# Expert-choice top-k on two halves of the sample, and the prompt's route placed among expert 0's products

## The chip, the cores and the metric

The kernel runs on one core of a Trainium2 chip. The metric is the device time of one execution in microseconds; three runs of the kernel before took 1348.23, 1349.64 and 1349.87 us, median 1349.64. Five engines work side by side, each through its own list of instructions in order, and they meet only at semaphores: TensorE (PE, matrix products and transposes), VectorE (DVE), ScalarE (ACT), GpSimd (POOL) and SyncE (SP), which here does nothing but issue the large DMA loads.

## The reference, cut to what matters

640 tokens of width 1024 (512 of a sample, 128 of a prompt) go through one layer: modulated RMSNorm, a mixer, a gated residual, then a mixture of 16 experts in which each expert picks its tokens.

```
h2    = rmsnorm(x, norm2_w) * (1 + scale2) + shift2
probs = softmax(h2 @ router_w)                     # per token, 16 experts
gates, idx = top_k(probs.T, 2 * N / 16)            # per expert: 64 of 512 sample tokens, 16 of 128 prompt tokens
xe    = h2[idx]
h     = silu(xe @ w1) * (xe @ w3)                  # 1024 -> 2048
ye    = (h @ w2) * gates
x     = x + gate2 * (zeros.at[idx].add(ye))
y     = rmsnorm(x, final_norm_w)
```

Sample and prompt are routed apart, each among its own tokens. Everything is in float32.

## The kernel before, in words

The work is in two large stages. The first (the trunk, to about 340 us) makes the adaLN vectors, the input projection, the linear attention and the gating, and the output projection, for five tiles of 128 tokens: tiles 0 to 3 are the sample, tile 4 (`ST`) is the prompt. The second runs the experts: expert 0 written out, 1 to 14 in a hardware loop, 15 written out. An expert is 192 up products and 96 down products of 512 columns on 32 stationary columns, four of them side by side in the four column groups of TensorE; a float32 product is two records in the trace. Its slots are three parts of 32: parts 0 and 1 are the sample's 64 rows, part 2 is the prompt's 16.

**Weights.** An expert's weights are 12 chunks of 2 MB: m = 0 to 7 are w1 and w3 by turns over four steps `k2` of two `kt` each, m = 8 to 11 are w2. They go through a ring of six slots. SP issues load m as soon as the slot's last content has been read (`wait_expert_chunk_read`): for the ring's second turn that is the semaphore `w13_read`, raised after the last up product of a chunk. For expert 0, loads 0 to 2 are issued at 302.6 us; load 3 waits until the slot of the output weights' first half is free; after load 3, SP waits for `gathered` (L623) and then issues loads 4 and 5.

**The order in between.** PSUM has eight banks. A planner (`job_numbers`, with banks given by hand in `PLACED`) counts the jobs of each bank in the order in which TensorE fills them; `filled` and `stored` semaphores hold each job behind the one before it in its bank. The order of work on each engine is the order in which it is written. On TensorE, after the attention:
- `pS` (L1174): four transposes bring the probabilities of the sample to 16 partitions (experts) by 512 tokens.
- `mix_out(ST, 0)` and `mix_out(ST, 1)` (L1080): the output projection of the prompt.
- `ada_product(11)` (L775): the last adaLN product, half ahead of and half behind a wait for the sample's top-k; at that wait `slotsS` (L1182) transposes the list of chosen tokens.
- `gate2_product(0)` (L987, L988), a spare product (`spare_products`, L1060: a product whose result nobody reads), `route_turn(ST)` (L1094: eight transposes of the prompt tile), another spare product, `route_parts(ST)` (L1106), eight transposes of the gathered sample rows (`XS`, L1195), `route_sum(ST)` (L1116).
- Expert 0 (L1233). It first runs its products for parts 0 and 1 alone over `k2` 0 and 1 and puts small work behind single `kt` steps of it by the table `behind`: the prompt's probabilities, all slot lists, `gate2_product(1)`, the prompt's rows. Then a second pass over `k2` 0 and 1 does part 2, and releases the chunks; from `k2` 2 on all three parts run together. The down products (L1249, L1260) follow.

On VectorE the sample's top-k (`top_round`, L1976) is eight rounds of MAX8 (L1982, the eight largest), FIND_INDEX8 (L1983) and MATCH_REPLACE8 (L1987, takes them out), each waiting for the one before. After it come the copy of the slots, then for the prompt: `store_route(ST)`, `x1_mean(ST)`, `store_logit_parts(ST)`, then `sample_rows()` (scale and shift of the first half of the gathered rows), the logits, softmax and two rounds of top-k on 128 columns.

On GpSimd: gate and residual sum of the prompt for both halves (L711, L714, L720), with the indirect gather of the sample's 64 rows (L717) ahead of the last sum; then `save_rows(ST)` writes the tile and its normalised rows (`xn_dram`), and after that write and the slot lists comes the gather of the prompt's rows (L725) and of expert 1's (L696).

ScalarE copies the output products and adaLN rows, squares and scales the prompt tile, and does the exponentials.

## Time and profile before

| | |
|---|---|
| median of three runs | 1349.64 us |
| profiled execution | 1349.42 us |
| its span, first to last instruction | 1347.6 us |
| TensorE busy | 1331.6 us, 99% of the span |
| mean granted clock of TensorE | 0.995 |
| VectorE, ScalarE, GpSimd busy | 444.6, 167.0, 110.0 us |
| mean DMA traffic | 349 GB/s; 419 to 431 GB/s in most slices of the experts' stage |

The span is what the views of the trace cover; the execution takes 1.8 us more around it. A row "start, us, engine, line, operation, out<-in, shape, count" is a run of like instructions, with the idle time ahead of it and what ended that in brackets. A granted clock of 1.00 is 2.4 GHz, 0.50 is 1.2 GHz. Ends of matmuls are modelled, so from a run of products the reader takes the distance between starts.

### The profile page before, as it was taken

The page shows a single profiled execution, that of the slowest core. Times are in us where ns is not written, and L with a number is a line of the kernel's source. Part 1 is how long each engine was busy: PE and PEld are TensorE (multiplying, and loading weights), DVE is VectorE, ACT ScalarE, POOL GpSimd, SP SyncE. Part 2 cuts the span into 40 slices and gives each one's busy share as a digit, 9 for nine tenths or more (in the row PEclk, how much of TensorE's full clock was granted, in tenths as well). Part 3 has the DMA queues.
Part 4 walks back from the last instruction along what each step waited for, and adds up shares of the span by engine and source line. Part 5 has one row for each costly group of instructions (what it writes and reads, how often), then busy time and mean ns, then how long its engine had stood idle before and what let it go on. Part 6 is the DMA issues. An engine that isn't in the chain of part 4 may idle for free.

```text
span 1347.6 us, 24014 instructions
## 1 busy us (share of the span) xinstructions
PE 1331.6 (99%) x10681; PEld 471.4 (35%) x10681; DVE 444.6 (33%) x801; ACT 167.0 (12%) x272; POOL 110.0 (8%) x115
## 2 busy tenths in 40 slices
PE   8999999998999999999999999999999999999997
PEld 3544545554333333333333333333333333333332
DVE  3189876646221213031221212140312212121405
ACT  3443514222300000000000000000000000000002
POOL 0300000111200001010100000010101000000000
PEclk8999999999999999999999999999999999999999
DMA  9733730218699999999999999999999999999995
GB/s 315 248 125 133 250 116 26 87 63 343 233 427 416 426 419 426 420 423 424 415 431 416 427 419 426 420 426 420 419 426 414 429 417 426 418 422 419 428 408 232
DMA packets 64225, 470.86 MB, mean 349 GB/s; under 512 B 5560, under 2 KB 17669, under 8 KB 39615
## 3 DMA queue, kind: packets, MB, share of 16 engines
q1 hardware_dynamic: 57184, 451.56, 81.0%
q0 software_dynamic: 6192, 18.44, 4.5%
q8 instruction: 25, 0.41, 0.1%
q10 hardware_dynamic: 814, 0.37, 0.1%
q14 instruction: 10, 0.07, 0.0%
HBM read 456.98 MB, written 13.37 MB: 349 GB/s over the span
## 4 chain that ended last, share of the span: by engine, by line
PE 95%; DVE 3%; ACT 1%; issue 1%; POOL 0%; POOLq 0%; DVEq 0%
PE psum L1233 49%; PE psum L1249 15%; PE psum L832 10%; PE psum L1260 8%; PE psum L1080 4%; PE psum L874 2%; PE psum L775 1%; PE psum L839 1%; PE psum L919 1%; DVE both L1983 0%; DVE feat L2099 0%; DVE both L1982 0%; ACT feat L1599 0%; PE psum L1014 0%; PE psum L1009 0%
## 5 line engine op out<-in xcount | busy, mean ns | idle before, releaser
L1233 PE MATMUL psum<-ring,both 128*32 128x512 f32 x6144 | 663.8, 592 | 0.3 <-issue 0.3
L1233 PEld LDWEIGHTS psum<-ring,both 128*32 128x32 f32 x6144 | 199.5, 110 | 457.6 <-issue 457.4
L2139 DVE TENSOR_TENSOR both<-both,psum 128x512 f32<-128x512 f32 x48 | 50.5, 1053 | 557.0 <-PE psum L1233 557.0
L1249 PE MATMUL psum<-ring,both 128*32 128x512 f32 x2048 | 231.1, 592 | 0.0
L1587 ACT ACTIVATE both<-psum 128x512 f32<-128x512 f32 x48 | 28.7, 598 | 929.6 <-PE psum L1233 929.6
L832 PE MATMUL psum<-ring,feat 128*128 128x512 f32 x320 | 139.1, 593 | 0.0
L1249 PEld LDWEIGHTS psum<-ring,both 128*32 128x32 f32 x2048 | 66.6, 110 | 153.2 <-issue 153.2
L1260 PE MATMUL psum<-ring,both 128*32 128x512 f32 x1024 | 118.3, 592 | 0.0
L696 POOL DMA_INDIRECT both<-xn_dram,both x45 | 49.6, 1102 | 583.5 <-DVE both L2150 574.1
L832 PEld LDWEIGHTS psum<-ring,feat 128*128 128x128 f32 x320 | 60.2, 190 | 74.0 <-issue 73.8
L2169 DVE SCALAR_TENSOR_TENSOR both<-psum,both 64x512 f32<-64x512 f32 x32 | 24.0, 749 | 174.8 <-PE psum L1260 174.6
L1080 PE MATMUL psum<-ring,both 128*128 128x512 f32 x160 | 70.5, 594 | 0.0
L1260 PEld LDWEIGHTS psum<-ring,both 128*32 128x32 f32 x1024 | 33.3, 110 | 76.6 <-issue 76.0
L1673 DVE SCALAR_TENSOR_TENSOR both<-ring,silu_c,both 128x512 f32<-128x512 f32 x88 | 58.8, 745 | 0.0
L738 POOL DMA_INDIRECT acc_dram<-both x15 | 22.0, 1469 | 267.1 <-DVE both L2184 267.1
L1080 PEld LDWEIGHTS psum<-ring,both 128*128 128x128 f32 x160 | 29.7, 190 | 34.3 <-issue 34.3
L2143 DVE STREAM_TRANSPOSE both<-both 128x512 f32<-128x512 f32 x48 | 34.1, 711 | 1.7
L874 PE MATMUL psum<-feat,ring 128*128 128x512 f32 x64 | 29.1, 597 | 0.0
L2150 DVE STREAM_TRANSPOSE both<-both 128x256 f32<-128x256 f32 x45 | 25.2, 613 | 0.0
L2184 DVE SCALAR_TENSOR_TENSOR both<-psum,both 64x512 f32<-64x512 f32 x30 | 22.5, 749 | 7.7 <-PE psum L1249 7.5
L2175 DVE TENSOR_TENSOR both<-both 32x512 f32<-32x512 f32 x32 | 21.9, 683 | 0.8
L685 POOL TENSOR_TENSOR ring<-ring 128x512 f32<-128x512 f32 x5 | 6.4, 1273 | 172.9 <-DVE ring L1829 172.7
(303 smaller groups left out, 589.1 us busy)
## 6 DMA issues: line engine op xcount, KB each, us to landing
ring<-in_exp_w_dram SPq DMA_DIRECT2D x192, 2048.0 KB, 14.7
ring<-in_ada_w_dram SPq DMA_DIRECT2D x8, 2048.0 KB, 7.8
ring<-in_w_in_dram SPq DMA_DIRECT2D x4, 2048.0 KB, 15.2
ring<-in_ada_w_dram SPq DMA_DIRECT2D x6, 1024.0 KB, 12.6
ring<-in_w_out_dram SPq DMA_DIRECT2D x2, 2048.0 KB, 12.7
acc_dram<-x POOLq DMA_DIRECT2D x5, 512.0 KB, 3.0
xn_dram<-feat POOLq DMA_DIRECT2D x5, 512.0 KB, 2.9
x<-acc_dram SPq DMA_DIRECT2D x5, 512.0 KB, 15.4
```

What stands on the lines that cost most here:

```text
L696: pool.indirect_dma_start(out=xq[:, part, :], out_offset=None, in_=xn2_dram.rearrange("t (a n) -> (t a) n", a=4), in_offset=bass.IndirectO ...
L832: mm = nc.tensor.matmul(bank(n), hT[:, kt, t * P:(t + 1) * P], w[:, kt, :], start=(kt == 0), stop=(kt == KT - 1))
L874: return nc.tensor.matmul(bank(JOB["qkS", m]), w[:, kt, m * P:(m + 1) * P], hT[:, kt, 0:SAMPLE], start=(kt == 0), stop=(kt == KT - 1))
L1080: mm = nc.tensor.matmul(bank(n), mixT[:, t % 2, kt, :], w[:, kt, :], start=(kt == 0), stop=(kt == KT - 1))
L1233: mm = nc.tensor.matmul(role_bank(role)[f4 * PART:(f4 + 1) * PART, :], xe[:, kt, part * PART:(part + 1) * PART], w[:, kt % 2, f4 * 512:(f4 ...
L1249: mm = nc.tensor.matmul(role_bank("Y_A")[at:at + PART, :], h[:, c, part * PART:(part + 1) * PART], w[:, f, half * 512:(half + 1) * 512], s ...
L1260: mm = nc.tensor.matmul(role_bank("Y_B")[at:at + PART, :], h[:, c, 2 * PART:PADDED], w[:, f + odd, half * 512:(half + 1) * 512], start=(c ...
L1587: role_stored(nc.scalar.activation(silu_h[:, r % 2, :], role_bank(role), ACT.Silu), role)
L1673: ins = nc.vector.scalar_tensor_tensor(sums[:, w, :], rows[:, kt, :], scale, sums[:, w, :], ALU.mult, ALU.add)
L2139: role_stored(nc.vector.tensor_tensor(h_rows[:, part, :].rearrange("p (c a) -> p a c", a=PART), silu_h[:, part % 2, :].rearrange("p (a c) ...
L2143: nc.vector.transpose(h[:, :, part * PART:(part + 1) * PART], h_rows[:, part, :].rearrange("p (c a) -> p c a", a=PART))\
L2150: ins = nc.vector.transpose(xe[:, :, part * PART:(part + 1) * PART], xq[:, part, :].rearrange("p (i k) -> p k i", k=KT))
```

## The change

- `pS` is made by two transposes of 48 columns each: tiles t and t + 2 land together, on partitions 0 to 15 and 32 to 47. `top_round` then works on 48 partitions by 256 columns (tokens 0 to 255 for an expert on the lower rows, 256 to 511 on partitions 32 to 47; the rows between hold other tiles' values and are not used). Eight rounds give the 64 largest of each half, sorted down.
- A merge follows: the upper half's list is read backwards and compared place by place with the lower one's; where the lower value is at least as large its index is taken, else the upper index plus 256. That set is the 64 largest of all 512. The values are merged by a maximum.
- On TensorE the transpose `slotsS` moves behind `kt` 4 of `mix_out(ST, 1)`, `ada_product(11)` runs in one piece, one spare product stays, then come the gathered sample rows, then `route_turn(ST)`, then expert 0.
- `route_parts(ST)`, `route_sum(ST)` and `gate2_product(0)` go into the table `behind`. Expert 0's first pass for parts 0 and 1 covers `k2` 0, 1 and 2; the second pass for part 2 covers the same three.
- On GpSimd the second half's gate goes behind the gather. On VectorE `sample_rows()` goes ahead of `store_route(ST)`.
- SP waits, after load 4 of expert 0, for the write of all normalised rows (`xn2_saved`) before it issues load 5.
- Banks and job order follow; the remaining edits name partitions 0 to 15 of the lists where the whole was meant.

```diff
--- before.py
+++ after.py
@@ -100,7 +100,7 @@
 SUMMED = range(4, 10)
 
 PLACED = {("adaR", 10): 6, ("mT", ST, 0): 7, ("mT", ST, 1): 3, ("pS",): 2, ("out", ST, 0): 0, ("out", ST, 1): 1, ("adaR", 11): 3,
-          ("slotsS",): 7, ("g2", 0): 7, ("hT", ST, 0): 5, ("hT", ST, 1): 6, ("lgT", ST): 4, ("XS", 0): 3, ("XS", 1): 6, ("logit", ST): 5,
+          ("slotsS",): 7, ("g2", 0): 7, ("hT", ST, 0): 5, ("hT", ST, 1): 4, ("lgT", ST): 7, ("XS", 0): 2, ("XS", 1): 6, ("logit", ST): 5,
           ("pP",): 5, ("slots",): 5, ("g2", 1): 7, ("XP",): 6}
 
 
@@ -132,8 +132,8 @@
         if t >= 3:
             names += [("lgT", t - 3)]
     names += [("adaR", 10), ("hT", ST - 1, 0), ("hT", ST - 1, 1), ("logit", ST - 2), ("lgT", ST - 1), ("logit", ST - 1)]
-    names += [("mT", ST, 0), ("mT", ST, 1), ("pS",), ("out", ST, 0), ("out", ST, 1), ("adaR", 11), ("slotsS",), ("g2", 0)]
-    names += [("hT", ST, 0), ("hT", ST, 1), ("lgT", ST), ("XS", 0), ("XS", 1), ("logit", ST)]
+    names += [("mT", ST, 0), ("mT", ST, 1), ("pS",), ("out", ST, 0), ("slotsS",), ("out", ST, 1), ("adaR", 11)]
+    names += [("XS", 0), ("XS", 1), ("hT", ST, 0), ("hT", ST, 1), ("lgT", ST), ("logit", ST), ("g2", 0)]
     names += [("pP",), ("slots",), ("g2", 1), ("XP",)]
     numbers, in_bank, turn = {}, [0] * BANKS, 4
     for name in names:
@@ -277,9 +277,12 @@
         zeros = both[:, 14848:15360]
         wsT = both[:, 14848:15360].rearrange("p (g n) -> p g n", g=GROUPS)
         sgu_w = both[:, 15360:15872]
-        top_work = both[0:EXPERTS, 10240:10880]
-        top_at = both[0:EXPERTS, 10880:10976].bitcast(U32)
-        top_val = both[0:EXPERTS, 10976:11072]
+        half_rows = slice(PART, PART + EXPERTS)
+        top_work = both[0:PART + EXPERTS, 10240:10496]
+        top_work_p = both[0:EXPERTS, 10496:10624]
+        top_at = both[0:PART + EXPERTS, 10880:10976].bitcast(U32)
+        top_val = both[0:PART + EXPERTS, 10976:11072]
+        half_val, half_at, first_at, half_mask = (both[0:EXPERTS, 10624 + CAP_S * i:10624 + CAP_S * (i + 1)] for i in range(4))
         top_rows = both[0:EXPERTS, 11072:12224].rearrange("p (i n) -> p i n", i=9)
         quarter_at = both[0:EXPERTS, 12224:12228].rearrange("p (a n) -> p a n", a=4)
         assert 12228 <= 10240 + 512 * ST
@@ -622,6 +625,8 @@
                 load_expert_chunk(m, 0)
                 if m == 3:
                     sp.wait_ge(gathered, 16)
+                if m == 4:
+                    sp.wait_ge(xn2_saved, 16 * TILES)
             for m in range(RING, EXPERT_LOADS):
                 wait_expert_chunk_read(sp, m - RING, 0)
                 load_expert_chunk(m, 0)
@@ -706,16 +711,19 @@
             wait_filled(pool, JOB["o", ST])
             nc.gpsimd.memset(xe[:, :, SLOTS:PADDED], 0.0).then_inc(xe_zeroed, 1)
             cols = [slice(half * 512, (half + 1) * 512) for half in range(2)]
-            for half in range(2):
+            def prompt_gate(half):
+
                 wait_stored(pool, JOB["out", ST, half])
                 nc.gpsimd.tensor_tensor(out_tmp[:, half, :], out_tmp[:, half, :], gate1_rows[:, 1, cols[half]], ALU.mult).then_inc(residual_step, 1)
-                if half == 0:
-                    pool.wait_ge(residual_step, 1)
-                    nc.gpsimd.tensor_tensor(x[:, ST, cols[0]], x[:, ST, cols[0]], out_tmp[:, 0, :], ALU.add).then_inc(residual_step, 1)
+
+            prompt_gate(0)
+            pool.wait_ge(residual_step, 1)
+            nc.gpsimd.tensor_tensor(x[:, ST, cols[0]], x[:, ST, cols[0]], out_tmp[:, 0, :], ALU.add).then_inc(residual_step, 1)
             pool.wait_ge(xn2_saved, 16 * ST)
             wait_stored(pool, JOB["slotsS",])
             pool.indirect_dma_start(out=xe_rows[0:CAP_S, :], out_offset=None, in_=xn2_dram[0:SAMPLE, :],
                                     in_offset=bass.IndirectOffsetOnAxis(ap=slot_first_s[0:CAP_S, 0:1], axis=0)).then_inc(gathered, 16)
+            prompt_gate(1)
             pool.wait_ge(residual_step, 3)
             nc.gpsimd.tensor_tensor(x[:, ST, cols[1]], x[:, ST, cols[1]], out_tmp[:, 1, :], ALU.add).then_inc(x1_ready, 1)
             save_rows(ST)
@@ -1078,6 +1086,8 @@
                 wait_bank_free(pe, n)
                 for kt in range(KT):
                     mm = nc.tensor.matmul(bank(n), mixT[:, t % 2, kt, :], w[:, kt, :], start=(kt == 0), stop=(kt == KT - 1))
+                    if behind is not None and kt == behind[0]:
+                        behind[1]()
                 filled(mm, n)
 
             def by_row(rows):
@@ -1170,22 +1180,22 @@
             pe.wait_ge(probs_ready, 1)
             n = JOB["pS",]
             wait_bank_free(pe, n)
-            for t in range(ST):
-                mm = nc.tensor.transpose(bank(n)[0:EXPERTS, t * P:(t + 1) * P], probs[:, t, 0:EXPERTS], ident)
+            for t in range(2):
+                three = probs[:, t:t + 3, :].rearrange("p t e -> p (t e)")
+                mm = nc.tensor.transpose(bank(n)[0:PART + EXPERTS, t * P:(t + 1) * P], three, ident)
             filled(mm, n)
+
+            def sample_slots():
+
+                pe.wait_ge(top_rows_ready, 1)
+                n = JOB["slotsS",]
+                wait_bank_free(pe, n)
+                filled(nc.tensor.transpose(bank(n)[:, 0:EXPERTS], top_rows[:, 0, :], ident[0:EXPERTS, 0:EXPERTS]), n)
+
             mix_out(ST, 0)
-            mix_out(ST, 1)
-            ada_product(11, range(0, 1))
-            pe.wait_ge(top_rows_ready, 1)
-            n = JOB["slotsS",]
-            wait_bank_free(pe, n)
-            filled(nc.tensor.transpose(bank(n)[:, 0:EXPERTS], top_rows[:, 0, :], ident[0:EXPERTS, 0:EXPERTS]), n)
-            ada_product(11, range(1, 2))
-            gate2_product(0)
+            mix_out(ST, 1, (4, sample_slots))
+            ada_product(11)
             spare_products("lgT", (ST,), 1)
-            route_turn(ST)
-            spare_products("lgT", (ST,), 1)
-            route_parts(ST)
             pe.wait_ge(gathered, 16)
             for half in range(2):
                 n = JOB["XS", half]
@@ -1195,7 +1205,7 @@
                     mm = nc.tensor.transpose(bank(n)[:, j * CAP_S:(j + 1) * CAP_S], by_row(xe_rows[0:CAP_S, :])[:, kt, :],
                                              ident[0:CAP_S, 0:CAP_S])
                 filled(mm, n)
-            route_sum(ST)
+            route_turn(ST)
             pe.wait_ge(xe_zeroed, 1)
             wait_stored(pe, JOB["XS", 0])
 
@@ -1267,22 +1277,25 @@
                 if not first:
                     pe.wait_ge(xe_ready, expert)
                 if first:
-                    behind = {(0, 0, 0): prompt_probs, (0, 1, 0): all_slots, (0, 1, 1): lambda: gate2_product(1), (1, 1, 0): prompt_rows}
-                    for k2 in range(2):
+                    behind = {(0, 0, 0): [lambda: route_parts(ST)], (0, 0, 1): [lambda: route_sum(ST)], (0, 1, 0): [lambda: gate2_product(0), prompt_probs],
+                              (1, 0, 1): [all_slots], (1, 1, 0): [lambda: gate2_product(1)], (2, 1, 0): [prompt_rows]}
+                    for k2 in range(3):
+                        if k2 == 2:
+                            wait_stored(pe, JOB["XS", 1])
                         for which in range(2):
                             w = up_chunk(which, k2)
                             for kt in (2 * k2, 2 * k2 + 1):
                                 for r in (0, 1):
                                     up(which, r, kt, w)
-                                if (k2, which, kt % 2) in behind:
-                                    behind[k2, which, kt % 2]()
+                                for work in behind.get((k2, which, kt % 2), ()):
+                                    work()
                     wait_stored(pe, JOB["XP",])
                     wait_stored(pe, JOB["XS", 1])
                 for k2 in range(KT // 2 - 1):
                     for which in range(2):
                         w = up_chunk(which, k2)
                         for kt in (2 * k2, 2 * k2 + 1):
-                            for r in ((2,) if first and k2 < 2 else range(PARTS)):
+                            for r in ((2,) if first and k2 < 3 else range(PARTS)):
                                 mm = up(which, r, kt, w)
                         mm.then_inc(w13_read, 1)
                 w_last = [None, None]
@@ -1976,22 +1989,23 @@
             def top_round(work, r, name=None, last=False):
 
                 eight = slice(8 * r, 8 * r + 8)
-                values = work if name is None else bank(JOB[name,])[0:EXPERTS, 0:work.shape[1]]
+                rows = slice(0, work.shape[0])
+                values = work if name is None else bank(JOB[name,])[rows, 0:work.shape[1]]
                 if name is not None:
                     wait_filled(dve, JOB[name,])
-                link(nc.vector.max(top_val[:, eight], values))
-                ins = nc.vector.max_index(top_at[:, eight], top_val[:, eight], values)
+                link(nc.vector.max(top_val[rows, eight], values))
+                ins = nc.vector.max_index(top_at[rows, eight], top_val[rows, eight], values)
                 if last:
                     link(ins)
                     return
-                ins = nc.vector.match_replace(out=work, in_to_replace=top_val[:, eight], in_values=values, imm_value=-1.0)
+                ins = nc.vector.match_replace(out=work, in_to_replace=top_val[rows, eight], in_values=values, imm_value=-1.0)
                 if name is None:
                     link(ins)
                 else:
                     stored(ins, JOB[name,])
                     wait_stored(dve, JOB[name,])
 
-            work_s, work_p = top_work[:, 0:SAMPLE], top_work[:, SAMPLE:TOK]
+            work_s, work_p = top_work, top_work_p
             rounds_s, rounds_p = CAP_S // 8, CAP_P // 8
             store_route(ST - 1)
             store_logits(ST - 2)
@@ -2002,13 +2016,18 @@
             softmax(0, ST)
             for r in range(rounds_s):
                 top_round(work_s, r, "pS" if r == 0 else None, last=(r == rounds_s - 1))
-            nc.vector.tensor_copy(top_rows[:, 0, 0:CAP_S], top_at[:, 0:CAP_S]).then_inc(top_rows_ready, 1)
+            own_val, own_at = top_val[0:EXPERTS, 0:CAP_S], top_at[0:EXPERTS, 0:CAP_S]
+            link(nc.vector.tensor_copy(half_val, top_val[half_rows, CAP_S - 1::-1]))
+            nc.vector.tensor_scalar(top_rows[:, 0, 0:CAP_S], top_at[half_rows, CAP_S - 1::-1], float(SAMPLE // 2), None, ALU.add)
+            nc.vector.tensor_tensor(half_mask, own_val, half_val, ALU.is_ge)
+            link(nc.vector.tensor_copy(first_at, own_at))
+            nc.vector.copy_predicated(top_rows[:, 0, 0:CAP_S], half_mask.bitcast(I32), first_at).then_inc(top_rows_ready, 1)
             n = JOB["slotsS",]
             wait_filled(dve, n)
             stored(nc.vector.tensor_copy(slot_first_s, bank(n)[:, 0:EXPERTS]), n)
             wait_stored(dve, n)
-            nc.vector.tensor_copy(top_rows[:, 1, 0:CAP_S], top_val[:, 0:CAP_S]).then_inc(slots_ready, 1)
-            nc.vector.tensor_copy(top_rows[:, 1, CAP_S:P], top_val[:, 0:CAP_S])
+            nc.vector.tensor_tensor(top_rows[:, 1, 0:CAP_S], own_val, half_val, ALU.max).then_inc(slots_ready, 1)
+            nc.vector.tensor_tensor(top_rows[:, 1, CAP_S:P], own_val, half_val, ALU.max)
 
             xe_parts = ((slice(0, CAP_S), 0), (slice(CAP_S, SLOTS), 1))
 
@@ -2033,10 +2052,10 @@
                 wait_filled(dve, n)
                 stored(modulate(bank(n), 0, link, xe_parts[:1]), n)
 
+            sample_rows()
             store_route(ST)
             x1_mean(ST)
             store_logit_parts(ST)
-            sample_rows()
             store_logits(ST)
             wait_stored(dve, JOB["logit", ST])
             softmax(ST, TILES)
...
```

## Rows read from the trace of the kernel before

**Rows 1.** The page's table of engines: busy us, share of span, instructions.

```profile
PE 1331.6 (99%) x10681; PEld 471.4 (35%) x10681; DVE 444.6 (33%) x801; ACT 167.0 (12%) x272; POOL 110.0 (8%) x115
```

**Rows 2.** Waits of TensorE: total us, times, longest. One whose idle lay near 26 us.

```profile
PE psum L775 <- issue: 1.7, 1, 1.7
```

**Rows 3.** TensorE in order: start us, us, operation, count, [idle before <-releaser].

```profile
319.46 0.60 PE L1174 MATMUL psum<-consts,probs 128*16 128x128 f32 x4 [0.99 <-DVE probs L1973]
319.90 13.91 PE L1080 MATMUL psum<-ring,both 128*128 128x512 f32 x32
333.74 1.06 PE L775 MATMUL psum<-ring,silu_c 128*32 128x512 f32 x8
336.94 0.24 PE L1182 MATMUL psum<-consts,both 16*128 16x16 f32 x1 [2.13 <-DVE both L2005]
337.10 1.93 PE L775 MATMUL psum<-ring,silu_c 128*32 128x512 f32 x8
338.97 1.83 PE L987 MATMUL psum<-consts,gate_pick 128*64 128x512 f32 x2
...
341.71 0.91 PE L1060 MATMUL psum<-consts 128*128 128x384 f32 x2
342.46 1.05 PE L1094 MATMUL psum<-consts,x 128*128 128x128 f32 x8
...
344.38 0.65 PE L1106 MATMUL psum<-both,router_amp 128*32 128x128 f32 x16 [0.23 <-DVE both L1914]
344.96 1.09 PE L1195 MATMUL psum<-consts,both 64*128 64x64 f32 x8
...
346.63 1.92 PE L1233 MATMUL psum<-ring,both 128*32 128x512 f32 x16 [0.26 <-issue]
```

**Rows 4.** Window: start:end us, PE, PEld, DVE, ACT, POOL busy, PEclk, DMA share, GB/s.

```profile
337.40:340.00 2.60, 2.60 (x10) 0.29 (x2) 0.28 (x2) 0.59 (x1) 1.74 (x2) 0.50 0.04 9
```

**Rows 5.** TensorE in order of time, in expert 0.

```profile
354.78 1.07 PE L987 MATMUL psum<-both,gate_pick 128*64 128x512 f32 x2
...
361.90 1.05 PE L1221 MATMUL psum<-consts,both 16*128 16x16 f32 x8
362.88 29.39 PE L1233 MATMUL psum<-ring,both 128*32 128x512 f32 x272
392.09 3.62 PE L1249 MATMUL psum<-ring,both 128*32 128x512 f32 x32
```

**Rows 6.** VectorE in order of time, the two top-k stretches.

```profile
322.27 0.68 DVE L1982 MAX8 both<-both 16x8 f32<-16x512 f32 x1
...
335.20 0.68 DVE L1982 MAX8 both<-both 16x8 f32<-16x512 f32 x1
...
336.70 0.18 DVE L2005 CAST both<-both 16x64 f32<-16x64 uint32 x1
...
348.80 0.29 DVE L1982 MAX8 both<-psum 16x8 f32<-16x128 f32 x1 [0.66 <-PE psum L1206]
...
349.77 0.28 DVE L1982 MAX8 both<-both 16x8 f32<-16x128 f32 x1
```

**Rows 7.** GpSimd in order of time, between attention and expert 0.

```profile
334.51 1.26 POOL L711 TENSOR_TENSOR both<-both 128x512 f32<-128x512 f32 x1 [4.26 <-ACT both L1556]
338.25 0.99 POOL L717 DMA_INDIRECT both<-xn_dram,both  x1 [2.48 <-DVE both L2008]
339.26 1.28 POOL L720 TENSOR_TENSOR x<-x,both 128x512 f32<-128x512 f32 x1
...
357.06 0.90 POOL L725 DMA_INDIRECT both<-xn_dram,both  x1 [9.79 <-DMA xn_dram<-feat]
```

**Rows 8.** SP's weight loads: issues in order, and landing of those from 342 to 377.

```profile
342.04 0.33 SPq L588 DMA_DIRECT2D ring<-in_exp_w_dram  x1
...
366.58 2.04 SPq L588 DMA_DIRECT2D ring<-in_exp_w_dram  x2
...
DMA to landing us min/median/max: 7.6/11.5/17.7
```

More of the change, by code:

```diff
@@ L1071, in mix_turn, with mix_out @@
                     filled(mm, n)
-            def mix_out(t, half):
+            def mix_out(t, half, behind=None):
                 wait_stored(pe, JOB["mT", t, 0])
@@ L2046, in _ @@
                 to = CAP_S if i == 0 else 0
-                ins = nc.vector.tensor_scalar(top_rows[:, i, to:to + CAP_P], top_at[:, CAP_S:SLOTS], float(SAMPLE), None, ALU.add)
+                ins = nc.vector.tensor_scalar(top_rows[:, i, to:to + CAP_P], top_at[0:EXPERTS, CAP_S:SLOTS], float(SAMPLE), None, ALU.add)
                 if i == 0:
@@ L2063, in _ @@
                                                ALU.mult, ALU.add)
-            nc.vector.tensor_copy(top_rows[:, 3, 0:CAP_P], top_at[:, CAP_S:SLOTS])
+            nc.vector.tensor_copy(top_rows[:, 3, 0:CAP_P], top_at[0:EXPERTS, CAP_S:SLOTS])
             for at in range(3):
-                nc.vector.tensor_copy(top_rows[:, 2, at * PART:at * PART + CAP_P], top_val[:, CAP_S:SLOTS])
-            nc.vector.tensor_copy(top_rows[:, 2, PADDED:PADDED + CAP_P], top_val[:, CAP_S:SLOTS]).then_inc(top_rows_ready, 1)
+                nc.vector.tensor_copy(top_rows[:, 2, at * PART:at * PART + CAP_P], top_val[0:EXPERTS, CAP_S:SLOTS])
+            nc.vector.tensor_copy(top_rows[:, 2, PADDED:PADDED + CAP_P], top_val[0:EXPERTS, CAP_S:SLOTS]).then_inc(top_rows_ready, 1)
             n = JOB["slots",]
```

## Prediction

> **What bounds the kernel now.** The first view is the page's table of engines: TensorE is busy for 1331.6 of 1347.6 us [rows 1]. Nothing that only makes another engine faster can therefore move the end; the change can gain what TensorE waits, what it does slowly and what it does for nothing, and it can lose by new waits. The second view is TensorE in order of time between the attention part and expert 0 [rows 3]. There it waits 0.99 us for the softmax and 2.13 us for VectorE's top-k cast (L2005). The third view is the granted clock in narrow windows [rows 4]: from 337.4 to 340.0 it is 0.50, the 1.2 GHz level, right behind that 2.13 us of idle. So the wait is paid twice. The fourth view is TensorE from expert 0 on [rows 5]: from 362.88 to 392.09 it issues 272 matmul records in 29.21 us, 0.1074 us each, with no gap. In that stage the next view is the queue of weight loads [rows 8]: a weight chunk of 2 MB lands 7.6 to 17.7 us after its issue, and TensorE does not wait for one in any row of before. Whatever moves the start of the first down product (392.09) moves the end by as much, provided the weights keep up.
>
> The sum is made against the profiled execution: 1349.42 us, with a span of 1347.6. The median of the runs is 1349.64, 0.2 us higher, and I put the result on that.
>
> **Top-k on halves.** A round on 512 columns has a pitch of (335.20 - 322.27) / 6 = 2.155 us, on 128 columns 349.77 - 348.80 = 0.97 [rows 6]. A straight line between them gives 1.365 us at 256 columns; I take no cost for 48 partitions in place of 16, since the engine handles partitions side by side in every row of the group. Still eight rounds are needed, each half may hold all 64. The old chain is 7 x 2.155 plus a last round of 1.50 without replacement (335.20 to 336.70). The new one is 7 x 1.365 + about 0.95 = 10.5 us. It starts at 322.27 - 2.155 = 320.11, less 0.22 as two transposes do the work of four (319.46 to 319.90 for four [rows 3]): 319.89, and ends at 330.40. Then come five small operations where one cast of 0.18 us stood. No row shows the reversed read or the small predicated copy; by the cast's row they are 0.1 to 0.3 us each, so 0.5 to 1.5 together. I take 0.9, nearest to five casts: the slot list is ready at 331.3.
>
> *Weighed against a rule.* Linked small operations follow one another here at little over the cast's own 0.18 us [rows 6]. The Trainium skill (VectorE: DVE Perf Modes, section on two Vector instructions with no wait between them) says that an instruction whose input starts in another quadrant of partitions than the last one's is held until everything earlier has finished. The merge alternates between partitions 32 to 47 and 0 to 15, so by that rule even its unlinked operations run one after another; it would put the list at about 331.5 instead of 331.3. No row of before shows such a pair.
>
> **TensorE up to expert 0.** Output products for the prompt: 13.84 us for 32 records, 0.4325 each [rows 3]. They now start at 319.68. The slots' transpose stands behind kt 4 of the second half, so behind record 26: 319.68 + 11.25 = 330.93. It waits 0.4 us there for the list (0 to 1.0 by the bounds above), takes 0.16, and the last 6 records end at 334.1. The adaLN product 11 follows in one piece: its first half took 1.06 us at full clock (333.74), its second 1.87 at half clock; together 1.95 at full, to 336.0. One spare product, 0.75 (341.71 to 342.46), to 336.8. Eight transposes of the gathered sample rows, about 1.0 (344.96), to 337.8. Eight of the prompt tile, 0.9 (342.46), to 338.7. Expert 0 starts at 338.7, before at 346.63.
>
> Who has to be on time for this:
> - The gather. POOL starts it 0.87 us after VectorE's copy of the slots (cast at about 337.4, gather at 338.25, itself 0.99 [rows 7]), and its landing lets SP issue the next weight load at 342.04 [rows 8], 2.8 us after POOL's part ends. New: transpose done at 331.5, copy 331.7, gather 332.6 to 333.6, landed 336.4; needed at 336.8. Slack 0.4 us. The prompt's first gate and sum on POOL are over by about 330, and the second gate is now behind the gather, so it delays nothing here.
> - The prompt tile's sum. The gate began at 334.51, 0.77 us behind the products, and took 1.26; the sum takes 1.28 [rows 7]. Both follow directly now: 334.1 + 0.8 + 1.3 + 1.3 = 337.5. Needed at 337.8. Slack 0.3. Before, it was ready at 340.54.
> - The first half of the gathered rows, scaled and shifted by VectorE, about 1 us behind their transposes (337.3): 338.3, needed at 338.7. VectorE now does this ahead of the prompt's route copy, which before delayed it into a wait of 0.26 us.
> If all three are late by their slack again, some 0.3 us is lost, no more than the wait that disappears.
>
> **What moves into expert 0.** Route partials 0.6 (344.38), logit sum about 0.3, and gate2 product 0. That took 2.74 us (338.97 to 341.71), most of it at half clock; its twin behind expert 0's steps has an L987 pair of 1.07 at full clock [rows 5], which makes it about 1.95. The interruptions cost too: from 346.63 to 362.88 there are 112 expert records, 12.03 us, and 3.8 us of inserted work, so four switches cost 0.4. Two more places: 0.2. Sum 3.05 us. Their suppliers have room: partials are wanted at 340.6 and the copies of the turned tile end near 339.7; the prompt's probabilities are wanted at 347.1 and, 1.8 us behind the logit sum, are there at 344.9; all slots are wanted some 5.3 us after that transpose where 3.6 were enough before; the prompt's rows 11.9 us after the slots where 9.0 were. Before, the gather of these rows sat 9.79 us until the write of the normalised rows had landed [rows 7], as that write ran beside two weight chunks. Now SP holds the last chunk (m = 5) until it has landed. I cost that at nothing: issue at 345 to 350, landing by 7.6 to 358, and TensorE wants it at 363. What is queued behind it on SP are chunks that need a free slot after 368 anyway.
>
> **Without the memory** the first down product begins at 338.7 + (392.09 - 346.63) + 3.05 = 387.2, 4.9 us earlier. By causes: 2.13 us of wait, 1.75 of half clock (337.10 to 341.71 holds 2.85 us of full-clock work), one spare product 0.75, waits of 0.23 and 0.26, two transposes 0.22, less the new wait 0.4 and switches 0.2: 4.7, which agrees.
>
> **The ring, where something is given back.** A first pass of two k steps becomes one of three: all six chunks of the ring are read for the sample rows before any is released. Before, that pass ended at 364.6; SP issued the refill of the first chunk at 366.58, the next one 1.72 later [rows 8], and six chunks' worth of further work (4 short, 2 full: 4 x 1.72 + 2 x 5.15 = 17.2 us) lay between pass end and first use. Now the pass ends at 338.7 + 17.97 + 6.87 + 3.05 = 366.6, 2.0 us later than before, and only 6 x 1.72 = 10.3 us lie ahead of chunk 6: it is wanted at 376.9 and chunk 7 at 380.4. The refills go out at 368.6 and 370.3. Chunk 6, alone at first, needs about the 7.6 us of the smallest landing: 376.2, on time. Chunk 7, the second of the burst, took 11.5 us [rows 8]: 381.8. TensorE waits 1.4 us. The fifth chunk of the burst (issued at 376.9, 17.7 us) landed 14.8 us behind the second (368.3, 11.5 us), so 4.9 us a chunk. Chunk 8 lands at 386.7, and is wanted at 388.7; from there a chunk is used in 5.15 us and the queue stays ahead. So the gain is 4.9 - 1.4 = 3.5 us.
>
> *Weighed against a rule.* The landing of 11.5 us is that of the chunk issued at 368.3, with later ones behind it [rows 8]. The Trainium skill (DMA: Bandwidth & Descriptors, section on queues, rings and completion order) says that completion is not first in, first out across the engines that carry a copy. In strict order chunk 7 would land one chunk's 4.9 us behind chunk 6, at 381.1, and the wait would be 0.7 us; by the rule it may land later, and the row of 11.5 us, which I use, agrees with that.
>
> **Rivals.**
> 1. *No wait at the ring.* Chunk 7 lands within 10 us: fewer chunks behind it, or everything up to there is later than I think by a microsecond. For: my wait is only 1.4 us. Against: the same 1.72 us pitch of issues as before. Gain 4.9: 1344.7 us.
> 2. *The clock falls again.* A wait of 1.4 us, with the 0.4 ahead of it, ends in the 1.2 GHz level. For: 2.13 us did. Against: 1.7 us of idle near 26 us [rows 2] was followed by full clock, and so was 0.99. Price as before 1.75: gain 1.75, 1347.9 us, inside what cannot be told from no change.
> 3. *A cover is gone ahead of expert 0* (gather or prompt tile late by more than 2 us, since POOL and DMA now meet the last bytes of a weight chunk). For: slack of 0.3 to 0.4 only. Against: the DMA queues were idle then. Gain 1.5: 1348.1 us.
> 4. *Slower: the weight stream sets the pace.* Its refills start 2.0 us later than before. If chunk 7 lands as a chunk in a full queue does, 17.7 us [rows 8], it comes at 388.0, 7.6 us late: 4.9 - 7.6 = 2.7 us slower, 1352.3. It decides from a landing of 14.8 us on. For: the queue restarts from empty with six requests close together. Against: 17.7 is the fifth chunk of the burst.
>
> **Numbers.** Forecast 0.50, rival 1 0.20, rival 2 0.12, rival 3 0.11, rival 4 0.07. A run tells 0.2%, 2.7 us, from no change. The forecast's own spread is about 0.9 us (merge, slacks, landing), so 0.8 of it is faster by more than that, nearly all of rival 1, little of 2 and 3: faster 0.62, same 0.31, slower 0.07. Range 1344.3 to 1349.2: rivals 1 to 3 are in it. Time 1349.6 - 3.5 = 1346.1 us.
>
> **What would show it.** MAX8 on 48x256 with a round of about 1.37 us; the slots' transpose at 331.3 with a wait under 1 us; granted clock 1.00 all through; expert 0's first up product at 338.7; one wait on the ring of about 1.4 us near 380 inside the up products; the first down product near 388.6. It is wrong if that product does not begin between 386.5 and 390.5, or if the wait falls elsewhere.

## The result: 3.4 us slower, and where the profile says so

Over 20 runs the changed kernel takes 1353.04 us (1350.86 to 1355.27), the one before, in runs beside it, 1349.61 (1348.23 to 1353.15). The ratio is 1.0028, 95% interval 1.0022 to 1.0034: slower by 3.4 us, where 3.5 us faster was forecast. The profiled execution took 1353.21 us, its span is 1351.4, the mean granted clock 0.995.

The part of the kernel that was changed did become faster. TensorE of the changed kernel in order of time, the same columns as in [rows 3]:

```profile
320.25 11.40 PE L1088 MATMUL psum<-ring,both 128*128 128x512 f32 x26
331.89 0.23 PE L1193 MATMUL psum<-consts,both 16*128 16x16 f32 x1 [0.24 <-DVE both L2024]
332.05 2.84 PE L1088 MATMUL psum<-ring,both 128*128 128x512 f32 x6
334.82 1.92 PE L783 MATMUL psum<-ring,silu_c 128*32 128x512 f32 x16
...
339.63 1.92 PE L1243 MATMUL psum<-ring,both 128*32 128x512 f32 x16
...
381.47 7.07 PE L1243 MATMUL psum<-ring,both 128*32 128x512 f32 x64 [0.19 <-DMA ring<-in_exp_w_dram]
388.36 3.62 PE L1259 MATMUL psum<-ring,both 128*32 128x512 f32 x32
...
444.01 7.07 PE L1243 MATMUL psum<-ring,both 128*32 128x512 f32 x64 [0.46 <-DMA ring<-in_exp_w_dram]
```

In this trace everything ahead of the change is 0.42 us late (the first transpose of the probabilities is at 319.88, in [rows 3] at 319.46). With that taken off, the slots' transpose is at 331.5, expert 0 begins at 339.2 and its first down product at 387.9, against 392.09 in [rows 5]: a gain of 4.15 us. The wait of 2.13 us is 0.24, and TensorE goes through the adaLN product at full clock (16 records in 1.92 us).

The loss stands a thousand microseconds further on. TensorE's waits of the changed kernel (total, times, longest), then its last expert, then the last expert of the kernel before:

```profile
PE psum L1270 <- DMA ring<-in_exp_w_dram: 4.7, 2, 3.0
...
PE psum L1243 <- DMA ring<-in_exp_w_dram: 0.6, 2, 0.5
```

```profile
1316.10 3.62 PE L1259 MATMUL psum<-ring,both 128*32 128x512 f32 x32
1319.53 3.62 PE L1270 MATMUL psum<-ring,both 128*32 128x512 f32 x32
1324.88 1.92 PE L1270 MATMUL psum<-ring,both 128*32 128x512 f32 x16 [1.73 <-DMA ring<-in_exp_w_dram]
1329.76 3.11 PE L1270 MATMUL psum<-ring,both 128*32 128x512 f32 x16 [2.96 <-DMA ring<-in_exp_w_dram]
1332.62 11.05 PE L1259 MATMUL psum<-ring,both 128*32 128x512 f32 x96
```

```profile
1319.09 3.62 PE L1249 MATMUL psum<-ring,both 128*32 128x512 f32 x32
1322.52 7.05 PE L1260 MATMUL psum<-ring,both 128*32 128x512 f32 x64
1329.39 10.48 PE L1249 MATMUL psum<-ring,both 128*32 128x512 f32 x96
```

The last expert's down products began 3.0 us earlier than before (1316.10 against 1319.09) and ended 3.8 us later (1343.7 against 1339.9). In between TensorE waited 1.73 and 2.96 us for the last two weight chunks, and behind the second wait it ran at 1.2 GHz, the lower level of its clock. The window after it (start:end, length, busy PE, PEld, DVE, ACT, POOL, granted clock, DMA share, GB/s):

```profile
1331.00:1332.00 1.00, 1.00 (x12) 0.35 (x8) 0.00 (x0) 0.00 (x0) 0.00 (x0) 0.50 1.01 414
```

The account between the two profiles: -4.15 (up to the first down product), +0.42 (late ahead of the change), +0.74 (expert 1: 408.96 to 471.50 is 62.54 us, before 61.80), +4.69 (the two waits), +2.1 (what else the last down products took longer: 27.57 us less 20.78 less 4.69; most of it half clock), together +3.8, the difference of the spans. Of the 0.74 us of expert 1, 0.46 are the wait at 444.01; for the other 0.28 the view shows no idle time.

**What was spent.** The view that explains it is SP's issues with their landing. First the changed kernel: its first refill of the ring, then the landings (minimum, median, maximum, us from issue to landing) of the twelve loads issued from 390 to 452 us, nearly all of expert 1, and of the twelve issued from 1210 to 1272 us, the last of expert 14 and the first of the last expert. Then the same two windows for the kernel before. I call them "expert 1" and "expert 14":

```profile
369.33 0.33 SPq L591 DMA_DIRECT2D ring<-in_exp_w_dram  x1
...
DMA to landing us min/median/max: 20.1/24.2/25.5
...
DMA to landing us min/median/max: 12.5/15.9/17.3
```

```profile
DMA to landing us min/median/max: 17.5/18.3/18.9
...
DMA to landing us min/median/max: 10.5/11.3/12.1
```

A load is issued when its slot has been read, and its use comes five other chunks later (5 x 5.15 = 25.8 us). A landing of 18 us leaves 7 to 8 us until the use, one of 25 next to nothing. I call what is left the lead. In expert 1 the lead of the changed kernel is 5.9 us smaller than before, and thirteen experts later it is still 4.6 smaller: it grows by only some 0.5 us per expert (18.3 to 11.3 in thirteen), and by 0.6 in the changed kernel (24.2 to 15.9). The reason is in the DMA rows for 61.8 us, one expert, in the kernel before:

```profile
DMA packets 1980, 26.07 MB, mean 422 GB/s; under 512 B 257, under 2 KB 257, under 8 KB 433
...
q1 hardware_dynamic: 1740, 25.35, 96.5%
q0 software_dynamic: 240, 0.72, 4.3%
```

96.5 and 4.3%: the DMA engines are full. TensorE takes 61.8 us for an expert and the stream some 0.5 us less, so the two are within one per cent of each other, and of a lead that is lost at the start little is won back before the end. There it is called in: the accumulator's rows, 2.6 MB or 6.3 us at 416 GB/s, are issued ahead of the last three chunks, and the last expert uses chunks 9 to 11 for its short prompt products first. In the kernel before, chunk 10 was issued at 1303.9 and landed 18.8 us later, 3.3 us ahead of its use at 1326.0. In the changed one it was issued at 1300.9 and came at 1324.88, 24.0 us later. Chunk 11 had nothing to spare even in the kernel before: there the weight load of TensorE (PEld) for its products waited 0.61 us for it, just too little to hold up a product:

```profile
1327.56 0.25 PEld L1260 LDWEIGHTS psum<-ring,both 128*32 128x32 f32 x8 [0.61 <-DMA ring<-in_exp_w_dram]
```

So the 4.6 us that the landings of expert 14 are longer than before come out almost whole as the 4.69 us of waiting.

### The profile page after: what moved, and what is told of

It is laid out like the page before. It is cut to its first block, busy times and chain, and to the rows that moved or that the text cites. A ratio compares the mean times of both kernels' runs of the same rounds, so it can differ in the third digit from the quotient of the medians.

```text
span 1351.4 us, 24053 instructions
## 1 busy us (share of the span) xinstructions
PE 1331.9 (99%) x10677; PEld 471.6 (35%) x10677; DVE 439.5 (33%) x805; ACT 167.0 (12%) x272; POOL 109.9 (8%) x115
## 4 chain that ended last, share of the span: by engine, by line
PE 91%; DMA 5%; DVE 2%; issue 1%; SPq 1%; ACT 0%; POOLq 0%; POOL 0%; DVEq 0%
PE psum L1243 46%; PE psum L1259 15%; PE psum L840 10%; PE psum L1270 8%; DMA ring<-in_exp_w_dram 4%; PE psum L1088 4%; PE psum L882 2%; PE psum L783 1%; SPq L573 1%; PE psum L927 1%; DMA ring<-in_ada_w_dram 1%; PE psum L1022 0%; PE psum L1017 0%; PE psum L1104 0%; PE psum L983 0%
## 5 line engine op out<-in xcount | busy, mean ns | idle before, releaser
L690 POOL TENSOR_TENSOR ring<-ring 128x512 f32<-128x512 f32 x5 | 6.4, 1272 | 172.9 <-DVE ring L1842 172.8
## 6 DMA issues: line engine op xcount, KB each, us to landing
ring<-in_exp_w_dram SPq DMA_DIRECT2D x192, 2048.0 KB, 19.3
```

## The experiments

Theory 1 is the lead. There are ten runs; each is given against runs of the kernel before on the same chip, and where two runs are compared here, it is by these ratios, as not all ran on one chip.

**e1_two_steps: undo the longer first pass.** All else of the change stays; small work behind the steps is moved to fit.

```diff
-                              (1, 0, 1): [all_slots], (1, 1, 0): [lambda: gate2_product(1)], (2, 1, 0): [prompt_rows]}
-                    for k2 in range(3):
-                        if k2 == 2:
-                            wait_stored(pe, JOB["XS", 1])
+                              (1, 0, 0): [all_slots], (1, 1, 1): [prompt_rows, lambda: gate2_product(1)]}
+                    for k2 in range(2):
...
-                            for r in ((2,) if first and k2 < 3 else range(PARTS)):
+                            for r in ((2,) if first and k2 < 2 else range(PARTS)):
```

> The changed kernel with expert 0's first pass back on two k steps (the second pass releases chunks earlier); small work behind the steps is moved forward to fit. Theory 1, the lead of the weight stream: the stream runs at the DMA engines' full rate, barely faster than TensorE uses it, so a later refill is never made up and is paid in the last expert, where 2.5 MB of accumulator rows go ahead of the last chunks. Here the refills begin about 4 us before those of the kernel before (near 362.5 on its clock) and TensorE is about 4 us ahead as well, so the landings in expert 1 are back near 18 to 20 us and no wait is left in the last expert: 1345.5 us. Theory 2, what costs is the new order ahead of expert 0 (gather and bank shifts, SP's wait for the normalised rows) through the timing of later gathers and scatters: it stays near 1353 us with the waits in the last expert.

Measured: 1347.77 us (1345.69 to 1349.37) against 1349.14, ratio 0.9983 (0.9971 to 0.9996). Theory 1 holds: landings in expert 1 of 18.3 us as before, no wait for weights in the last expert. But it is 2.3 us slower than expected. TensorE in the place where the small work moved, and two windows behind it (columns as above):

```profile
359.95 1.05 PE L1231 MATMUL psum<-consts,both 16*128 16x16 f32 x8 [1.46 <-issue]
360.93 1.44 PE L995 MATMUL psum<-both,gate_pick 128*64 128x512 f32 x2
...
362.00:363.00 1.00, 1.00 (x5) 0.21 (x8) 0.00 (x0) 0.00 (x0) 0.00 (x0) 0.50 0.00 0
363.00:364.00 1.00, 1.00 (x8) 0.19 (x3) 0.00 (x0) 0.00 (x0) 0.00 (x0) 0.50 0.00 0
```

The prompt's rows were wanted at 358.49, 6.0 us after the slots' transposes began (352.48), and 3.2 us after GpSimd's part of their gather had ended (355.32). TensorE waited 1.46 us, and the clock fell behind it. The view names no releaser for this wait; that it was the gather's landing is inferred. (The profiled execution took 1349.37 us, the slowest of the ten.) From the first transposes of the probabilities to the first down product this trace takes 70.25 us (320.82 to 391.07), that of e7 below 67.94: 2.3 us, as much as the time is off.

**e2_three_steps: the longer pass alone, in the kernel before.**

```diff
-                    for k2 in range(2):
+                    for k2 in range(3):
+                        if k2 == 2:
+                            wait_stored(pe, JOB["XS", 1])
...
-                            for r in ((2,) if first and k2 < 2 else range(PARTS)):
+                            for r in ((2,) if first and k2 < 3 else range(PARTS)):
```

> The kernel before with one edit: expert 0's first pass covers three k steps instead of two. TensorE's work is the same. Theory 1: refills begin 6.9 us later (near 373.4), the landings in expert 1 rise from 18.3 to about 24 us, and the last expert waits 5 us or more for weights: 1356 us, slower. Theory 2: nothing of the order ahead of expert 0 is changed, so within 1 us of the kernel before: 1350 us.

Measured: 1357.65 us (1356.0 to 1358.42) against 1349.14, ratio 1.0059 (1.004 to 1.0077): 8.5 us slower, though TensorE has the same work in almost the same order. (Its profiled execution took 1356.0 us, the lowest of its runs; the last section has a reason for 1.7 us of that.) Landings in expert 1, and the last expert:

```profile
DMA to landing us min/median/max: 21.2/24.2/25.4
...
1327.74 1.92 PE L1260 MATMUL psum<-ring,both 128*32 128x512 f32 x16 [1.96 <-DMA ring<-in_exp_w_dram]
1332.60 3.55 PE L1260 MATMUL psum<-ring,both 128*32 128x512 f32 x16 [2.94 <-DMA ring<-in_exp_w_dram]
```

The same landing of 24.2 and the same pair of waits as in the changed kernel. Theory 2 of this run falls.

**e3_thin_rows and e6_before_thin: nearly nothing ahead of the last chunks.** Both kernels with

```diff
-                        sp.dma_start(x[:, t, :], acc_dram[t * P:(t + 1) * P, :]).then_inc(acc_loaded[t], 16)
+                        sp.dma_start(x[:, t, 0:64], acc_dram[t * P:(t + 1) * P, 0:64]).then_inc(acc_loaded[t], 16)
```

> The changed kernel, but of the accumulator rows that the last expert's stage loads only the first 64 of 1024 columns are read, 0.16 MB in place of 2.6 MB; the final norm of those rows is then not the reference's. Theory 1: the lead that is left (landings near 16 us in expert 14) is enough when nothing is put ahead of the last chunks, so the wait of 4.7 us in the last expert and the half clock behind it go: 1346.5 us. Theory 2, SP is held in the last expert by expert 14's scatter (it waits for it before these loads) and not by bytes: the wait stays, 1352 to 1353 us.

> Control for the thin rows: the kernel before, of the accumulator rows only 64 of 1024 columns loaded in the last expert's stage (so the norm of those rows is not the reference's). Theory 1: the kernel before has no wait for weights there, so nothing is gained: 1349 us, within 1 us. If these loads cost the tail something by themselves: 1 to 3 us faster, and then that much of the gain of the same edit on the changed kernel is not the weights' wait.

Measured: the changed kernel 1346.80 us (1345.92 to 1350.01) against 1349.14, ratio 0.998 (0.9967 to 0.9993); the kernel before 1349.12 (1347.85 to 1349.71) against 1349.66, ratio 0.9995 (0.9985 to 1.0004). So the rows' loads cost nothing that can be told from zero where the lead was there, and about 6 us where it was spent (1.0028 to 0.998 of 1350 us is 6.5; less the control's 0.6, which cannot be told from no difference). SP issues them as before, the rows from 1291.20 and the next chunk at 1295.98 (changed: 1290.96 and 1295.74), so theory 2 of e3, SP held by the scatter, falls: what changed is the bytes ahead of the chunks. With them thin the last expert's row has no wait:

```profile
1319.77 7.05 PE L1270 MATMUL psum<-ring,both 128*32 128x512 f32 x64
```

**e4_topk_alone: the other half of the change.** The kernel before with the two transposes of 48 columns, `top_round` on 48 x 256 and the merge.

> The kernel before with the top-k on two halves alone (two transposes, rounds on 48 x 256, the merge); order of the work, banks and ring as before. The wait of 2.13 us at the slots' transpose and the half clock behind it go, everything after is 4 us earlier, the refills too, so by theory 1 the lead is that of the kernel before: 1345.5 us. If the half clock was not a consequence of that wait: 1347.3 us. By theory 2 (an earlier TensorE alone is caught up by the weights in the last expert, whenever the refills begin): 1349 to 1350 us.

Measured: 1346.14 us (1345.69 to 1347.67) against 1349.14, ratio 0.9977 (0.9965 to 0.9989): 3.0 to 3.1 us faster. The wait of 2.13 us is gone, the refills begin at 362.94 and the first down product at 388.45. Both are earlier by the same 3.6 us, the landings in expert 1 are 18.1, nothing is lost at the end. That TensorE may come earlier if the refills do too speaks against the last theory of that text.

**e5_last_order: use the late chunks later.** The changed kernel with one more product group between:

```diff
                     for i in range(4):
                         mm = down_prompt(i, down_chunk(i))
+                        if i == 1:
+                            down_sample(1, down_chunk(1))
                     role_filled(mm, "Y_B")
-                    for i in range(1, 4):
+                    for i in range(2, 4):
```

> The changed kernel with one edit in the last expert: chunk 9's sample products come right behind its prompt products, so chunks 10 and 11 are wanted 3.4 us later. Theory 1 (the weights land too late for the short prompt products, by 1.73 and then 2.96 us, and the second wait drops the clock): the first wait goes, of the second about 1.4 us stays, the half clock (1.7 us) mostly goes: about 5 us faster than the changed kernel, 1347 to 1348.5 us. Theory 3, the loss is bytes alone (the stream ends so late that order does not matter, the last chunk's landing sets the end): no more than 1 us better, 1352 us.

Measured: 1348.65 us (1348.2 to 1350.18) against 1349.66, ratio 0.9994 (0.9985 to 1.0004). Against the changed kernel's ratio of 1.0028 that is some 4.6 us better, without one byte less or a refill earlier:

```profile
1327.44 1.90 PE L1270 MATMUL psum<-ring,both 128*32 128x512 f32 x16
1331.27 1.92 PE L1270 MATMUL psum<-ring,both 128*32 128x512 f32 x16 [1.93 <-DMA ring<-in_exp_w_dram]
1333.01 7.05 PE L1259 MATMUL psum<-ring,both 128*32 128x512 f32 x64
```

One wait is left, of 1.93 us where 1.4 was expected, and the products behind it run at full clock. (The profiled execution took 1350.18 us, the slowest of its runs.) The new order has a price of its own: at the end TensorE waits 2.98 us for ScalarE's square, where it was 2.44.

**e8_no_hold: load 5 without its wait.**

```diff
-                if m == 4:
-                    sp.wait_ge(xn2_saved, 16 * TILES)
```

> The changed kernel without SP's wait for the write of the normalised rows ahead of load 5. Theory 1: that load is early enough either way, and the refills do not depend on it: 1353 us, as changed. If the hold is a cause of the late stream: 1350 us or less. If it protects the prompt's gather: a wait before the prompt's rows, over 1353 us.

Measured: 1354.15 us (1352.99 to 1356.08) against 1349.66, ratio 1.0034 (1.002 to 1.0047). The landings in expert 1 are 24.2 us, and the last expert waits 1.61 and 2.94 us, as in the changed kernel. So the hold is neither the cause nor, as far as a difference of 0.0006 in overlapping intervals can tell, a protection.

**e7_two_steps_early_slots and e10_two_steps_again: the change with its lead given back.** Two k steps, and a table that leaves the prompt's gather time:

```diff
+                    behind = {(0, 0, 0): [lambda: route_parts(ST)], (0, 0, 1): [lambda: route_sum(ST)], (0, 1, 0): [prompt_probs, lambda: gate2_product(0)],
+                              (0, 1, 1): [all_slots], (1, 1, 0): [lambda: gate2_product(1), prompt_rows]}
+                    for k2 in range(2):
```

> The changed kernel with expert 0's first pass on two k steps, the prompt's probabilities put ahead of gate2 product 0 and all slots behind (0, 1, 1), so that the gather of the prompt's rows has about 8 us. Theory 1: refills near 362.9, landings in expert 1 of 18 us, no wait in the last expert; the wait of 1.46 us for the prompt's rows and the half clock behind it in the first two-step version are gone: 4 us faster than before, 1345.3 us. Rival: the gather lands late here too (over 8 us after the slots), 1347 us as the first two-step version.

> The two-step version with early slots again, beside the one with the other last order on the same chip: 4 us faster than before, 1345.7 us, with a wait for weights in the last expert between 0 and 1 us.

Measured: 1345.66 us (1344.82 to 1347.42) against 1349.66, ratio 0.9971 (0.9961 to 0.9981); again 1345.87 (1345.03 to 1347.4) against 1349.39, ratio 0.9975 (0.9966 to 0.9985). Faster than both kernels. Refills begin at 361.96, the first down product at 387.47. In the first profile, landings in expert 1 and the last expert:

```profile
DMA to landing us min/median/max: 17.3/17.9/18.7
...
1324.27 1.92 PE L1270 MATMUL psum<-ring,both 128*32 128x512 f32 x16 [1.03 <-DMA ring<-in_exp_w_dram]
```

A wait of 1.03 us for the very last chunk is there, and it is not in the second profile. As with chunk 11 before, the lead is just enough, with nothing over. How the gather's time was won is as expected: the rows are wanted 7.9 us after the slots' transposes, and TensorE does not wait.

**e9_two_steps_last_order: both.**

> The two-step version with early slots and, in the last expert, chunk 9's sample products behind its prompt products. Its profile still had one wait of 1.03 us for chunk 11. Theory: that wait goes, but the prompt's last products end 3.4 us later and the prompt's final rows then end about 0.5 us after the sample's last product, so the end moves by the difference: 0.5 us faster than that version, 1345.1 us. If the tail was the tighter bound: as much slower.

Measured: 1345.61 us (1345.24 to 1347.12) against 1349.39, ratio 0.9973 (0.9963 to 0.9982). There is no wait for weights, but the tail waits 3.0 us for ScalarE's square in place of 2.4; against e10 on the same chip no difference can be told, so the 0.5 us expected either way stays open.

What the runs have in common is the distance between the first refill and the first down product of expert 0, which is how much the stream is ahead when the steady part begins:

| kernel | first refill, us | first down product, us | distance | median landing in expert 1 | against before |
|---|---|---|---|---|---|
| before | 366.58 | 392.09 | 25.5 | 18.3 | |
| changed | 369.33 | 388.36 | 19.0 | 24.2 | 1.0028 |
| e2, longer pass alone | 371.76 | 391.07 | 19.3 | 24.2 | 1.0059 |
| e4, top-k alone | 362.94 | 388.45 | 25.5 | 18.1 | 0.9977 |
| e7, two steps | 361.96 | 387.47 | 25.5 | 17.9 | 0.9971 |

## Why the prediction was wrong, point by point

- **Top-k.** Right. A round on 48 x 256 has a pitch of 1.36 us (1.365 said), the rounds end at 330.8, 0.5 us after the 330.40 said, of which 0.42 is the trace's late start. The merge took 0.98 us (0.9):

```profile
321.70 0.42 DVE L1996 MAX8 both<-both 48x8 f32<-48x256 f32 x1
...
323.06 0.42 DVE L1996 MAX8 both<-both 48x8 f32<-48x256 f32 x1
...
330.85 0.18 DVE L2020 COPY both<-both 16x64 f32<-16x64 f32 x1
331.06 0.18 DVE L2021 TENSOR_SCALAR both<-both 16x64 f32<-16x64 uint32 x1
331.26 0.21 DVE L2022 TENSOR_TENSOR both<-both 16x64 f32<-16x64 f32 x1
331.40 0.17 DVE L2023 CAST both<-both 16x64 f32<-16x64 uint32 x1
331.61 0.22 DVE L2024 COPY_PREDICATED both<-both 16x64 f32<-16x64 int32 x1
```

  The rule of the Trainium skill that I weighed (VectorE: DVE Perf Modes, two Vector instructions with no wait between them) agrees where it can be seen. L2021 reads partitions 32 to 47 and its successor reads and writes 0 to 15: that one starts 0.20 us later, behind L2021's end at 0.18. L2023 stays on the same partitions as L2022, and starts 0.14 later, ahead of L2022's end at 0.21. It is worth under 0.1 us here, and the list was ready 0.1 us later than forecast once the late start is taken off.
- **TensorE up to expert 0.** Right: start at 339.2 without the late start, said 338.7. The half microsecond is in small terms that I took too low: the two transposes of 48 columns take 0.37 us where four took 0.44, so they save 0.07 and not 0.22; the last six records 2.77 (2.6); the tile's transposes 1.09 (0.9). The three slacks of 0.3 to 0.4 us held.
- **Work moved into expert 0, and 387.2 for the first down product without the memory.** Right within 0.6: 387.9, of which 0.19 is the wait for the ring. The clock's price was right too: e4 loses the wait of 2.13 us and comes to its first down product 3.8 us earlier (3.64, and 0.14 for the late start of its trace), so 1.6 us beyond the wait and the transposes, where 1.75 was said.
- **The ring near expert 0.** The refills' start was right (368.6 said, 368.9), the wait was not: 0.19 us instead of 1.4. Chunk 7 landed about 10.4 us after its issue, not 11.5, and was wanted half a microsecond later. That was the place where I looked for the danger, and rival 1 was the case there. But one trace does not settle it: e3 has the same instructions up to there, and in its trace chunk 7 landed 11.6 us after its issue (370.85) and TensorE waited 1.25 us; in e5 and e8 the waits are 0.20 and 0.28. Strict order, which I weighed and did not take, gives the landing better than the row of 11.5 us: chunk 7 came 4.9 us behind chunk 6 (376.5 and 381.5), 4.8 in e3.
- **The step that failed** is the sentence behind it: "from there a chunk is used in 5.15 us and the queue stays ahead". It compares 4.9 us a chunk with 5.15 and lets a debt of the ring vanish. The trace has two things that it leaves out. The stream also carries the gathers and scatters (0.72 MB an expert, 1.7 us at 422 GB/s), and at that rate a chunk takes 5.0 us and not 4.9; so its gain on TensorE is 0.5 us per expert and not 12 x 0.25 = 3. And the end asks for more than the middle: 2.6 MB of accumulator rows go in ahead of the last chunks, and the prompt's products want these chunks at 1.72 us intervals. I had measured what the ring could stand near 380 us, and not what it had to stand at 1325.
- **Rival 4**, slower with the weight stream as the bound, named the mechanism, at 0.07. Its place was wrong: it looked for one long landing of chunk 7 near 388, with 7.6 us of waiting there. That its 1352.3 us lies close to the measured 1353.04 is luck. The landing in expert 1, 18.3 us, and its slow fall to 11.3 were there to be read in the trace of before. With these rows the sum would have been: the lead falls by the 2.0 us later refill and the 4.9 us earlier product, 6.9 in all, and 1.3 are regained on the way (5.9 to 4.6); before, chunk 10 was 3.3 us early but chunk 11 just in time, so 5.6 us of waiting at the end. With 1.7 for the clock and the 4.9 gained that is 2.4 us slower. The trace has for it 4.69 of waiting, 2.1 for the clock and the rest, 0.74 in expert 1 and 4.15 gained: 3.4 without the late start, as measured.
- **What was said to show it.** The first down product was to begin between 386.5 and 390.5, near 388.6. It began at 388.36, and that this is so close is partly luck: a wait 1.2 us shorter than said, a start 0.42 and work 0.6 us later. The other two signs, full clock all through and one wait, near 380, were not met: the waits of any size are at 1324 and 1329, with the fall of the clock behind the second.

## What to carry to other kernels

When two resources are within a few per cent of each other, the distance between them is a stock and not a rate: before a step that holds buffers longer or lets the consumer start earlier, read the time from issue to landing at the start, in the middle and at the end of the steady part, and find the place where the stock is called in, which may be a thousand microseconds away. Of an edit that takes several steps at once, price the step that delays a release by its effect on the last consumer; here 3 us of the gain came from the top-k alone, and the longer pass cost about 8 (8.5 alone in e2; 7.7 between e7 and the changed kernel, which also differ in the place of small work). Once the lead is spent, using the late data later (e5) gives back 4.6 us of the 6.5 that sending less does (e3).

## What the runs showed of the hardware

The length of a wait does not tell whether the granted clock falls behind it. In the kernel before it fell behind 2.13 us at the slots' transpose; e2 and e6 have the same instructions up to there and the same wait, 2.12 us in both; in e6 it fell, in e2 it did not. TensorE of e2 at that place, and the window behind it (columns as above), beside [rows 4]:

```profile
336.88 0.23 PE L1182 MATMUL psum<-consts,both 16*128 16x16 f32 x1 [2.12 <-DVE both L2007]
...
338.00:339.00 1.00, 1.00 (x6) 0.19 (x2) 0.00 (x0) 0.59 (x1) 0.81 (x1) 1.00 0.00 0
```

Over all traces, from 20 us to the last down product, the level went to 0.50 behind waits of 1.46 (e1), 2.12 (e6), 2.13 (before), 2.94 (e2, e8) and 2.96 us (changed). It stayed at 1.00 behind 1.61 (e8), 1.73 (changed), 1.93 (e5), 1.96 and 2.12 us (e2), and behind 1.97 (e7) and 2.02 us (changed) near 26 us. So the row of 1.7 us of idle, which I used against rival 2, was no bound: a shorter wait was followed by the fall and longer ones were not, and the same wait can cost 1.6 us more or nothing from one execution to the next. That is also why one trace can be 1.7 us off another of nearly the same kernel: the profile of e2 reaches expert 0 1.7 us before that of the kernel before ([rows 3]: 346.63, there 344.94). At the last expert's first down product 0.4 us of it are left (1318.73 against 1319.09). What decides it was not settled by these runs.
